# adaLN of layer 0 from stationary float32 weight blocks, with the first projection chunk beside it

## The chip, the cores and the metric

The kernel runs on one core of a Trainium2 chip. The metric is device time in microseconds (us) of one execution. The engines are TensorE (PE in the rows; PEld is its weight load), VectorE (DVE), ScalarE (ACT), GpSimd (POOL) and SyncE (SP, which here only issues transfers).

## What is computed

One inference step of a two-layer backbone, in float32: 512 latent tokens and 128 context tokens, model width 2048. What matters for the change is the head of layer 0:

```python
def ada_modulate(x, cond, w_ada, b_ada, norm_g):
    mod = jax.nn.silu(cond) @ w_ada + b_ada          # (2048) @ (2048, 6144)
    shift, scale, gate = jnp.split(mod[:, None, :], 3, axis=-1)
    h = rms_norm(x, norm_g) * (1 + scale) + shift
    return h, gate
...
z = h @ w_in                                         # first projection of the layer
```

There are two condition vectors, c for the latent tokens and c_ctx for the context tokens. Shift and scale of layer 0 need the first 4096 columns of w_ada0, 33.6 MB, for a product with two rows. The projections then multiply all 640 tokens with w_in0.

## The kernel before

A weight chunk is 2048 x 512 and comes in 8 units of 256 x 512 (512 KB), through a ring of four landing buffers w_raw (RAW = 4), issued on SyncE's queue by load_chunk (L299). Full precision comes from splitting: ScalarE casts a 128 x 512 tile to w_hi (float32r, split_hi, L720), VectorE subtracts to give w_lo (split_lo, L1072), in rings of four. SyncE refills a landing buffer when w_lo has been made from it (wait at L297). A projection tile (L533) is, for each of five token tiles, three products of 128 x 512: hT_hi with w_hi, hT_hi with w_lo, hT_lo with w_hi. They add up over 16 tiles kt in five banks of PSUM, which ScalarE then copies to stage (evacuate, L738).

The order at the start is this. Eighteen small loads (L309 to L321) fetch the condition vectors, norms, biases and tables, as rows; ten transposes on TensorE (L604 to L607) turn them into columns (vcol, bsT, ws_t). Then eight chunks of w_ada0 go through the same ring and the same splits: ada_products (L553) keeps four columns of the condition (two vectors, high and low part, in cst) stationary and streams w_hi and w_lo; VectorE copies the four result rows (L1095), and ada_finish (L562) turns them into columns of modcol by small products, with the row block stationary and two columns moving. Meanwhile GpSimd loads x row tile by row tile and ScalarE sums its squares (square_x, L796).

After the last chunk VectorE computes the row norms, and x is loaded again in four column blocks, slot(F, b). For each tile kt the feed is: scale a block by the norm (feed_block, L1156), five transposes on TensorE (feed_turn, L512), scale and shift (L1181) to h5, cast to hT_hi on ScalarE (feed_hi, L757), subtract to hT_lo on VectorE (feed_lo, L1166). In project_chunk the turns run FEED = 3 tiles ahead of the products. From the second chunk (C_L0 + 1) on, adaLN of layer 1 is summed on VectorE (ada_tile) and finished by sum_finish (L576): eight float32 products with a block of ada_sum stationary and one column moving.

All waits are written by hand as semaphore counts, and each engine runs its own list in order.

Of the kernel before, what the change touches and what calls it, by code (L numbers as in the profile page):

```python
# [14 lines left out]
F32 = mybir.dt.float32  # L15
# [6 lines left out]
P = 128  # L22
# [15 lines left out]
N_SETUP = 6 + 3 + 3 + 4 + 2  # L38
# [3 lines left out]
C_ADA0 = 0  # L42
C_L0 = 8
C_P0 = 11
C_O0 = 19
C_L1 = 23
C_O1 = 39
C_END = 43
# [43 lines left out]
def kernel_program(nc, a, outs):  # L92
# [4 lines left out]
    with ctx:  # L97
# [17 lines left out]
        consts = sb("consts", [P, 258])  # L115
        ident = consts[:, 0:128]
        ones = consts[:, 128:256]
        sel_col = consts[0:4, 256:258]
        vcol = sb("vcol", [P, P])
        cst = sb("cst", [P, KT * 4 + P], F32R)  # L120
        ada_sum = sb("ada_sum", [P, 2, NC])
        modrow = ada_sum[0:4, 0, :]
        cond = sb("cond", [P, 32])
        modcol = [sb(f"modcol{l}", [P, 32, 2]) for l in range(2)]
# [25 lines left out]
        area = work[:, :].rearrange("p (a n) -> p a n", a=3)  # L150
        lam4 = area[:, 1, 1024:1280].rearrange("p (n d) -> p n d", n=4)
# [17 lines left out]

        sp_bufs = [stage[:, 0:4, :].rearrange("p t n -> p (t n)"), work[:, 0:D]]  # L170
        h5 = work[:, 5120:5120 + NTOK]
        junk = wT[0][:, 0:2, :].rearrange("p k q -> p (k q)")
# [40 lines left out]
        mod_ready = sem("mod_ready")  # L213
        setup_in = sem("setup_in")
        setup_pe = sem("setup_pe")
        setup_act = sem("setup_act")
        setup_dve = sem("setup_dve")
        xt_in = sem("xt_in")
# [63 lines left out]
        def _(sp):  # L282
# [10 lines left out]
            def load_chunk(c, name, col, first=False, ada=None, tail=None):  # L293

                for i in range(UNITS):
                    if not first or i >= RAW:
                        sp.wait_ge(w_lo_ready, c * KT + (2 * i + 2 - 2 * RAW))  # L297
                        sp.sem_inc(raw_taken, 1)
                    sp.dma_start(w_raw[:, i % RAW, :, :], unit(name, i)[:, :, bass.ds(col, NC)]).then_inc(  # L299
                        w_landed[i % RAW], 16)  # L300
                    if i < 2 and tail is not None:
                        load_ada(tail, (12 + 2 * i, 13 + 2 * i))
                    if i >= 2 and ada is not None:
                        load_ada(ada, (2 * i - 4, 2 * i - 3))

            rows = [("c", 0, 16, "o (r d) -> (o r) d"), ("c_ctx", 16, 16, "(r d) -> r d"),
                    ("norm_g0", 32, 16, "(r d) -> r d"), ("norm_g1", 48, 16, "(r d) -> r d")]
            for name, at, n, how in rows:
                sp.dma_start(area[at:at + n, 0, 0:P], a[name].rearrange(how, d=P)).then_inc(setup_in, 16)  # L309
            for l in range(2):  # L310
                sp.dma_start(area[64 + 32 * l:96 + 32 * l, 0, 0:P],
                             a[f"b_ada{l}"][0:2 * D].rearrange("(r d) -> r d", d=P)).then_inc(setup_in, 16)
            sp.dma_start(consts[:, :], a["layout"][:, 0:258]).then_inc(setup_in, 16)
            sp.dma_start(rope_c[:, :], a["rope"][0, 0]).then_inc(setup_in, 16)
            sp.dma_start(rope_s[:, :], a["rope"][0, 1]).then_inc(setup_in, 16)
            for t, name in ((gq, "q_norm_g0"), (gk, "k_norm_g0"), (gsub, "subln_g1")):
                sp.dma_start(t[:, :], a[name].unsqueeze(0).to_broadcast([P, P])).then_inc(setup_in, 16)
            for n, name in enumerate(("lambda_q1", "lambda_k1", "lambda_q2", "lambda_k2")):
                sp.dma_start(lam4[:, n, :], a[name].unsqueeze(0).to_broadcast([P, 64])).then_inc(setup_in, 16)
            sp.dma_start(area[0:8, 0, P:2 * P], a["b_s0"]).then_inc(setup_in, 16)  # L320
            sp.dma_start(area[:, 1, 0:1024].rearrange("p (g q) -> p g q", g=8),  # L321
                         a["w_s0"].rearrange("g p q -> p g q")).then_inc(setup_in, 16)

            load_chunk(0, "w_ada0", 0, first=True)
            with sp.Fori(1, 8) as i:
                load_chunk(i, "w_ada0", i * NC)
# [6 lines left out]
            load_chunk(C_L0, "w_in0", 4096)  # L333
# [45 lines left out]
        def slot(F, b):  # L379

            return blk[(b + (F == 2)) % 2]

# [11 lines left out]
        def attention_pe(pe, L, h, order=None, tiles=()):  # L394
# [45 lines left out]
            for kind in order or L.order:  # L440
# [26 lines left out]
                elif kind == "S":  # L467
                    if n == 0:
                        pe.wait_ge(s.t_free, h * NF + 4)
                        if L.n == 0:  # L470
                            pe.wait_ge(mod_free, 17 if isinstance(h, int) and h == 7 else h + 11)
# [30 lines left out]
        def _(pe):  # L502
            def feed_turn(F, kt):
# [7 lines left out]
                for t in range(TT):  # L511
                    last = nc.tensor.transpose(ps[:, TURN + t // TS, t % TS * P:(t % TS + 1) * P],  # L512
                                               slot(F, kt // 4)[:, t, kt % 4 * P:(kt % 4 + 1) * P], ident)
                last.then_inc(turn_ready, 1)

            def project_chunk(c, n, step=None, F=None):
# [6 lines left out]
                for kt in range(KT):  # L523
                    if F is not None:
                        if kt + FEED < KT:
                            feed_turn(F, kt + FEED)
                        pe.wait_ge(turn_free, 16 * F + kt + 1)
                    pe.wait_ge(w_lo_ready, c * KT + (kt + 1))
                    for t in range(TT):
                        if kt == 0:  # L530
                            pe.wait_ge(acc_free, n * 5 + (t + 1))
                        for i, (x, w) in enumerate(((hT_hi, w_hi), (hT_hi, w_lo), (hT_lo, w_hi))):
                            last = nc.tensor.matmul(ps[:, t, :], x[:, kt, t * P:(t + 1) * P], w[:, kt % RING, :],  # L533
                                                    start=(kt == 0 and i == 0), stop=(kt == KT - 1 and i == 2))
                        if kt == KT - 1:
                            last.then_inc(acc_ready, 1)
                        elif t == TT - 1:
                            last.then_inc(w_used, 1)
                        if step is not None:
                            step(kt * TT + t)  # L540

            def ada_products(c, n, before=None):

                if not isinstance(n, int) or n > 0:
                    pe.wait_ge(row_ready, n)
                for kt in range(KT):
                    if kt == 2 and before is not None:
                        ada_finish(before)  # L550
                    pe.wait_ge(w_lo_ready, c * KT + (kt + 1))
                    for i, w in enumerate((w_hi, w_lo)):
                        last = nc.tensor.matmul(ps[:, MOD, :], cst[:, kt * 4:kt * 4 + P], w[:, kt % RING, :],  # L553
                                                start=(kt == 0 and i == 0), stop=(kt == KT - 1 and i == 1))
                    last.then_inc(*((acc_ready, 5) if kt == KT - 1 else (w_used, 1)))

            def ada_finish(n):

                pe.wait_ge(row_ready, n + 1)
                pe.wait_ge(mod_free, n + 1)  # L560
                for k in range(4):
                    last = nc.tensor.matmul(ps[:, MOD_ROWS[0], 2 * k:2 * k + 2], modrow[:, k * P:(k + 1) * P],  # L562
                                            sel_col, start=True, stop=True)
                last.then_inc(mod_ready, 1)
# [38 lines left out]
            pe.wait_ge(setup_in, 16 * N_SETUP)  # L603
            nc.tensor.transpose(ps[:, 7, 0:P], area[:, 0, 0:P], ident)  # L604
            nc.tensor.transpose(ps[:, 7, P:P + 8], area[0:8, 0, P:2 * P], ident[0:8, 0:8])
            for g in range(8):
                last = nc.tensor.transpose(ps[:, 5 + g // 4, (g % 4) * P:(g % 4 + 1) * P],  # L607
                                           area[:, 1, g * P:(g + 1) * P], ident)
            last.then_inc(setup_pe, 1)
            pe.wait_ge(setup_dve, 1)  # L610
            ada_products(0, 0)
            with pe.Fori(1, 8) as i:
                ada_products(i, i, before=i - 1)
            ada_finish(7)

            project_chunk(C_L0, 0, F=0)
            project_chunk(C_L0 + 1, 1)
            project_chunk(C_L0 + 2, 2, finish_at(2, 8, False))

            def pair0(i, pace, order=None, tiles=(), ada=True):  # L620
# [3 lines left out]
                project_chunk(i + C_P0, i + 3, finish_at(2, i + 9, False, step) if ada else step)  # L624
# [10 lines left out]
            sum_finish(16, True)  # L635
            pe.wait_ge(mod_free, 18)
            project_chunk(C_O0, 11, F=1)
            with pe.Fori(1, 4) as j:
                project_chunk(j + C_O0, j + 11, finish_at(72, j + 16, True))
# [15 lines left out]
            sum_finish(20, True)  # L655
            pe.wait_ge(mod_free, 22)
            project_chunk(C_O1, 31, F=3)
            with pe.Fori(1, 4) as j:
                project_chunk(j + C_O1, j + 31, finish_at(72, j + 20, True))
# [55 lines left out]
        def _(act):  # L715
            def split_hi(c, kt):
                i = kt // 2
                act.wait_ge(w_landed[i % RAW], c * 16 * (UNITS // RAW) + 16 * (i // RAW + 1))
                wait_slot_used(act, c, kt)
                nc.scalar.copy(w_hi[:, kt % RING, :], w_raw[:, i % RAW, kt % 2, :]).then_inc(w_hi_ready, 1)  # L720
# [1025 lines left out]
```

## Time and profile before

| | |
|---|---|
| median of 3 timed runs | 2848.95 us (2845.6 to 2851.0) |
| profiled execution | 2847.76 us |
| its span | 2846.2 us |
| TensorE busy | 2586.5 us (91% of the span) |
| VectorE, ScalarE, GpSimd busy | 62%, 30%, 15% |
| bytes moved by DMA | 400.72 MB, mean 141 GB/s |
| mean granted TensorE clock | 0.96 of full |

Busy time of TensorE is that of pipelined products whose ends are modelled; where the pace of a product matters, it is read as the distance from one start to the next. In the tables of stretches PEclk is the granted clock: 1.00 is 2.4 GHz, 0.50 is 1.2 GHz. At the very start of a trace, before the first recorded change, 1.00 stands there too, and the pace of the products tells the clock. The prediction rests on the rows further below.

### The profile page before, as it was taken

The page shows a single profiled execution, that of the slowest core. Times are in us where ns is not written, and L with a number is a line of the kernel's source. Part 1 is how long each engine was busy: PE and PEld are TensorE (multiplying, and loading weights), DVE is VectorE, ACT ScalarE, POOL GpSimd, SP SyncE. Part 2 cuts the span into 40 slices and gives each one's busy share as a digit, 9 for nine tenths or more (in the row PEclk, how much of TensorE's full clock was granted, in tenths as well). Part 3 has the DMA queues.
Part 4 walks back from the last instruction along what each step waited for, and adds up shares of the span by engine and source line. Part 5 has one row for each costly group of instructions (what it writes and reads, how often), then busy time and mean ns, then how long its engine had stood idle before and what let it go on. Part 6 is the DMA issues. An engine that isn't in the chain of part 4 may idle for free.

```text
span 2846.2 us, 38995 instructions
## 1 busy us (share of the span) xinstructions
PE 2586.5 (91%) x12050; PEld 2050.7 (72%) x12050; DVE 1776.5 (62%) x3260; ACT 867.0 (30%) x1767; POOL 426.9 (15%) x483
## 2 busy tenths in 40 slices
PE   4779999998888979979999999999999999988995
PEld 3458877787766858868877777777777777766884
DVE  4665777777778546766445555565656555554675
ACT  4532223232222222223223333333333333322221
POOL 0000211122221110000021212121222211001001
PEclk9789999999999989989999999999999999998998
DMA  7844544444433365553432222222222222236555
GB/s 251 294 157 148 183 135 146 158 151 161 155 127 124 131 239 190 177 192 129 155 99 91 84 67 90 91 90 88 74 90 90 92 93 90 88 112 214 181 192 213
DMA packets 167001, 400.72 MB, mean 141 GB/s; under 512 B 14984, under 2 KB 16656, under 8 KB 161616
## 3 DMA queue, kind: packets, MB, share of 16 engines
q1 hardware_dynamic: 133152, 249.08, 27.3%
q0 software_dynamic: 33712, 149.96, 15.0%
q8 instruction: 67, 1.10, 0.2%
q14 instruction: 70, 0.57, 0.1%
HBM read 338.17 MB, written 63.18 MB: 141 GB/s over the span
## 4 chain that ended last, share of the span: by engine, by line
PE 68%; DVE 14%; DVEq 6%; DMA 4%; issue 4%; ACT 2%; POOL 0%; SPq 0%; ACTq 0%; POOLq 0%
PE ps L533 53%; PE ps L420 5%; DVE w_lo L1072 3%; PE ps L411 3%; PE ps L429 3%; DMA w_raw<-in_w_ada_dram 2%; DVEq L1099 2%; ACT w_hi L720 1%; DVE small L954 1%; DVE work L971 1%; DMA stage<-z 1%; PE ps L512 1%; DVEq L1161 1%; PE ps L553 1%; DVE work L1181 1%
## 5 line engine op out<-in xcount | busy, mean ns | idle before, releaser
L533 PE MATMUL ps<-w_hi,hT_hi 128*128 128x512 f32 x2800 | 1163.9, 416 | 14.2 <-issue 7.5
L533 PE MATMUL ps<-w_hi,hT_lo 128*128 128x512 f32 x2800 | 1107.3, 395 | 0.0
L533 PE MATMUL ps<-w_lo,hT_hi 128*128 128x512 f32 x2800 | 1106.1, 395 | 0.0
L1072 DVE TENSOR_TENSOR w_lo<-w_raw,w_hi 128x512 fp32r<-128x512 f32 x688 | 490.2, 719 | 407.2 <-ACT w_hi L720 392.8
L533 PEld LDWEIGHTS ps<-w_hi,hT_hi 128*128 128x128 f32 x2800 | 535.1, 191 | 137.7 <-issue 37.8
L533 PEld LDWEIGHTS ps<-w_hi,hT_lo 128*128 128x128 f32 x2800 | 533.3, 190 | 118.9
L533 PEld LDWEIGHTS ps<-w_lo,hT_hi 128*128 128x128 f32 x2800 | 535.7, 191 | 91.7 <-issue 1.4
L720 ACT CAST w_hi<-w_raw 128x512 fp32r<-128x512 f32 x688 | 421.1, 620 | 506.4 <-PE ps L533 440.3
L1106 DVE SCALAR_TENSOR_TENSOR ada_sum<-w_raw,cond,ada_sum 128x512 f32<-128x512 f32 x480 | 366.8, 805 | 37.7 <-issue 10.8
L681 ACT ACTIVATE work<-ps,small 128x640 f32<-128x640 f32 (+1 forms) x192 | 139.0, 724 | 579.9 <-DVE small L957 579.8
L954 DVE TENSOR_REDUCE small<-ps 128x1 f32<-128x640 f32 (+1 forms) x200 | 143.7, 718 | 106.0 <-PE ps L420 96.4
L411 PE MATMUL ps<-consts,work 128*128 128x128 f32 x744 | 125.3, 286 | 36.3 <-DVE work L971 16.6
L947 DVE TENSOR_TENSOR wT_lo<-ps,wT_hi 128x512 fp32r<-128x512 f32 (+2 forms) x168 | 93.5, 556 | 101.8 <-ACT wT_hi L670 100.3
L411 PEld LDWEIGHTS ps<-consts,work 128*128 128x128 f32 x744 | 91.4, 145 | 89.1 <-DVE work L971 23.4
L670 ACT CAST wT_hi<-ps 128x512 fp32r<-128x512 f32 (+2 forms) x168 | 80.3, 478 | 240.8 <-PE ps L411 239.9
L420 PE MATMUL ps<-kT_hi,qT_hi 64*128 64x320 f32 (+1 forms) x360 | 123.5, 343 | 6.6 <-ACT work L681 6.6
L512 PE MATMUL ps<-consts,work 128*128 128x128 f32 x320 | 56.9, 318 | 72.1 <-DVEq L1161 53.6
L420 PEld LDWEIGHTS ps<-kT_hi,qT_hi 64*128 64x128 f32 (+1 forms) x360 | 66.3, 184 | 65.7 <-issue 47.4
L420 PE MATMUL ps<-kT_hi,qT_lo 64*128 64x320 f32 (+1 forms) x360 | 108.9, 302 | 0.0
L420 PE MATMUL ps<-kT_lo,qT_hi 64*128 64x320 f32 (+1 forms) x360 | 108.6, 302 | 0.0
L553 PE MATMUL ps<-w_hi,cst 128*128 128x512 f32 x128 | 69.1, 540 | 42.5 <-DVE w_lo L1072 34.5
L512 PEld LDWEIGHTS ps<-consts,work 128*128 128x128 f32 x320 | 43.9, 162 | 88.5 <-DVEq L1161 34.5
(173 smaller groups left out, 2242.0 us busy)
## 6 DMA issues: line engine op xcount, KB each, us to landing
w_raw<-in_w_in_dram SPq DMA_DIRECT2D x216, 512.0 KB, 3.8
w_raw<-in_w_ada_dram SPq DMA_DIRECT2D x256, 256.0 KB, 3.0
z<-stage POOLq DMA_DIRECT2D x27, 1280.0 KB, 5.2
w_raw<-in_w_ada_dram SPq DMA_DIRECT2D x64, 512.0 KB, 5.1
w_raw<-in_w_out_dram SPq DMA_DIRECT2D x64, 512.0 KB, 4.2
work<-z POOLq DMA_DIRECT2D x72, 320.0 KB, 3.8
work<-in_x_sample_dram POOLq DMA_DIRECT2D x12, 1024.0 KB, 5.9
work<-o POOLq DMA_DIRECT2D x8, 1280.0 KB, 8.0
```

The costliest lines, as they stand in the source:

```text
L411: last = nc.tensor.transpose(ps[:, TURN, n * P:(n + 1) * P], src, ident)
L420: last = nc.tensor.matmul(ps[:, SC + b, 0:w], qT[x][r0:r0 + L.dk, q0:q0 + P], kT[y][r0:r0 + L.dk, k0:k0 + w], start=(i == 0), stop=(i == 2))
L429: last = nc.tensor.matmul(ps[:, TURN, 0:width], vv[x][:, vt, :], wT[y][:, k, 0:width], start=(k == 0 and i == 0), stop=(k == len(tiles) - ...
L512: last = nc.tensor.transpose(ps[:, TURN + t // TS, t % TS * P:(t % TS + 1) * P], slot(F, kt // 4)[:, t, kt % 4 * P:(kt % 4 + 1) * P], ident)
L533: last = nc.tensor.matmul(ps[:, t, :], x[:, kt, t * P:(t + 1) * P], w[:, kt % RING, :], start=(kt == 0 and i == 0), stop=(kt == KT - 1 and ...
L553: last = nc.tensor.matmul(ps[:, MOD, :], cst[:, kt * 4:kt * 4 + P], w[:, kt % RING, :], start=(kt == 0 and i == 0), stop=(kt == KT - 1 and ...
L681: nc.scalar.activation(dst if src.ndim == 2 else dst.rearrange("p (b w) -> p b w", b=2), src, ACT.Exp, bias=small[:, 20 + m:21 + m], scale ...
L720: nc.scalar.copy(w_hi[:, kt % RING, :], w_raw[:, i % RAW, kt % 2, :]).then_inc(w_hi_ready, 1)
L947: last_op = nc.vector.tensor_tensor(lo, ps[:, TURN, c0:c1], hi.bitcast(F32), ALU.subtract)
L954: nc.vector.tensor_reduce(small[:, 22 + m:23 + m], src, AX_X if src.ndim == 2 else mybir.AxisListType.XY, ALU.max)
L1072: nc.vector.tensor_tensor(w_lo[:, kt % RING, :], w_raw[:, i % RAW, kt % 2, :], w_hi[:, kt % RING, :].bitcast(F32), ALU.subtract).then_inc( ...
L1106: last = nc.vector.scalar_tensor_tensor(ada_sum[:, k, :], w, c, ada_sum[:, k, :], ALU.mult, ALU.add)
```

## The change

- The host prepares the condition vectors, norms and biases as columns (one load, vcol, on its own semaphore columns_in), and the transposed spatial bias and weights. The setup transposes on TensorE are gone. The other eleven setup loads go out one by one behind the weight units.
- w_ada0 is no longer split. For each landed unit, TensorE reads eight 128 x 128 float32 blocks of w_raw as the stationary operand, with the two condition columns moving, and adds columns of shift and scale up in one bank (ada0_unit). 64 units in all; VectorE reads columns for four tiles at a time (ada0_columns).
- The eight units of the first projection chunk (w_in0 at column 4096) are mixed into the order of loads (FIRST), and its turns and tiles into TensorE's order (beside): the first turn behind unit 15, the first tile behind unit 19, then a tile every four units; tiles 11 to 15 come behind the last unit.
- x is loaded once, in four column blocks that all stay (two in blk, one in stage, one in ada_raw and rope_a); ScalarE takes the squares of 20 pieces of 512 columns.
- Before it loads the second chunk, SyncE waits until all units are taken and all 16 turns are done.
- From there on only counts of chunks and semaphores change.

The core of the diff:

```diff
+N_ADA0 = 64
+W_UNIT_AFTER = {16: (0,), 24: (1,), 32: (2,), 40: (3,), 48: (4,), 56: (5,), 60: (6,), 64: (7,)}
+FIRST = [x for u in range(N_ADA0) for x in [("ada", u)] + [("w", j) for j in W_UNIT_AFTER.get(u + 1, ())]]
...
+            for n, (kind, u) in enumerate(FIRST):
+                if n >= RAW:
+                    before, v = FIRST[n - RAW]
+                    if before == "ada":
+                        sp.wait_ge(ada0_taken, v + 1)
+                    else:
+                        sp.wait_ge(w_lo_ready, 2 * v + 2)
+                    sp.sem_inc(raw_taken, 1)
...
+                sp.dma_start(w_raw[:, n % RAW, :, :], unit(name, i)[:, :, col:col + NC]).then_inc(w_landed[n % RAW], 16)
+                if 2 <= n < 2 + len(setup):
+                    sp.dma_start(*setup[n - 2]).then_inc(setup_in, 16)
...
-            load_chunk(C_L0, "w_in0", 4096)
+            sp.wait_ge(ada0_taken, N_ADA0)
+            sp.sem_inc(raw_taken, 1)
+            sp.wait_ge(turn_ready, KT)
+            sp.sem_inc(raw_taken, 1)
             load_chunk(C_L0 + 1, "w_in0", 3072, ada=shift_scale(0))
...
-                for kt in range(KT):
-                    if kt == 2 and before is not None:
-                        ada_finish(before)
-                    pe.wait_ge(w_lo_ready, c * KT + (kt + 1))
-                    for i, w in enumerate((w_hi, w_lo)):
-                        last = nc.tensor.matmul(ps[:, MOD, :], cst[:, kt * 4:kt * 4 + P], w[:, kt % RING, :],
-                                                start=(kt == 0 and i == 0), stop=(kt == KT - 1 and i == 1))
...
+            def ada0_unit(u):
+
+                n, m = ADA_AT[u], u // UNITS % 2
+                if u > 0 and u % 16 == 0:
+                    pe.wait_ge(ada0_read, u // 16)
+                pe.wait_ge(w_landed[n % RAW], 16 * (n // RAW + 1))
+                for k in range(2):
+                    kt = u % UNITS * 2 + k
+                    for x in range(4):
+                        last = nc.tensor.matmul(ps[:, MOD_ROWS[0], m * 8 + 2 * x:m * 8 + 2 * x + 2],
+                                                w_raw[:, n % RAW, k, x * P:(x + 1) * P], cond2[:, kt, :],
+                                                start=(kt == 0 and x == 0), stop=(kt == KT - 1 and x == 3))
+                last.then_inc(ada0_taken, 1)
...
+            beside = {}
+            for b in range(4):
+                beside[16 * b + 14 + 2 * (b == 0)] = [("turn", 4 * b)]
+            for b in range(3):
+                for x in range(4):
+                    beside.setdefault(16 * b + 20 + 4 * x, []).append(("project", 4 * b + x))
+                    if x > 0:
+                        beside[16 * b + 14 + 4 * x] = [("turn", 4 * b + x)]
+            beside[N_ADA0] += [x for k in (12, 13, 14) for x in (("turn", k + 1), ("project", k))] + [("project", 15)]
+
             pe.wait_ge(setup_dve, 1)
+            for u in range(N_ADA0):
+                ada0_unit(u)
+                for kind, kt in beside.get(u + 1, ()):
+                    if kind == "project":
+                        project_tile(C_L0, 0, kt, F=0)
+                        continue
+                    if kt == 0:
+                        pe.wait_ge(setup_in, 16 * N_SETUP)
+                    feed_turn(0, kt)
...
+            def ada0_columns(b):
+
+                dve.wait_ge(ada0_taken, 16 * b + 16)
+                for m in range(2):
+                    at = 4 * b + 16 * m
+                    last = nc.vector.tensor_tensor(modcol[0][:, at:at + 4, :],
+                                                   ps[:, MOD_ROWS[0], m * 8:m * 8 + 8].rearrange("p (k c) -> p k c", c=2),
+                                                   vcol[:, 64 + at:68 + at].unsqueeze(2).to_broadcast([P, 4, 2]), ALU.add)
+                last.then_inc(ada0_read, 1)
...
+            dve.wait_ge(sq_done, 4 * TT)
+            row_norms(partial=True)
+            feed_block(0, 0)
...
+            for kt in range(KT):
+                if kt % 2 == 0:
+                    split_lo(C_L0, kt)
+                    split_lo(C_L0, kt + 1)
+                if kt % 4 == 0:
+                    ada0_columns(kt // 4)
+                feed_mid(0, kt)
+                feed_lo(0, kt)
+                if kt % 4 == 1 and kt < 12:
+                    feed_block(0, kt // 4 + 1)
...
+            for b in range(4):
+                cols = slice(b * NC, (b + 1) * NC)
+                at = (blk[0], blk[1], stage, ada_raw)[b]
+                pool.dma_start(at[:, 0:TS, :], x0[0][:, :, cols]).then_inc(x0_in[b], 16)
+                pool.dma_start(block_tile(0, b, TS), x0[1][:, cols]).then_inc(x0_in[b], 16)
```

## Rows read from the trace of the kernel before

**Rows 1.** Busy time by stretch: start:end, length, then each engine, clock, DMA.
```profile
core 0: us, PE busy (x) PEld busy (x) DVE busy (x) ACT busy (x) POOL busy (x), PEclk, DMA share, GB/s
100.00:150.00 50.00, 32.72 (x97) 20.25 (x96) 29.14 (x47) 26.84 (x45) 2.57 (x4) 0.78 0.84 286
200.00:240.00 40.00, 38.42 (x188) 31.34 (x188) 27.41 (x47) 12.16 (x20) 0.71 (x2) 1.00 0.37 113
```
**Rows 2.** Chain of waits, 40 to 52 us: start, length, what it was.
```profile
43.25 7.89 DMA w_raw<-in_w_ada_dram
51.23 0.63 ACT w_hi L720
51.88 0.70 DVE w_lo L1072
```
**Rows 3.** Waits of SyncE's queue, 0 to 165 us: total, times, longest.
```profile
SPq L298 <- DVE w_lo L1072: 106.1, 65, 12.1
```
**Rows 4.** SyncE's issues in order of time, 0 to 30 us: start, length.
```profile
1.00 0.39 SPq L309 DMA_DIRECT2D work<-in_c_dram  x1
...
9.87 20.39 SPq L299 DMA_DIRECT2D w_raw<-in_w_ada_dram  x7
```
**Rows 5.** TensorE and ScalarE in order of time in the first projection chunk.
```profile
180.86 0.78 PE L533 MATMUL ps<-w_hi,hT_hi 128*128 128x512 f32 x1
...
182.72 0.45 PE L533 MATMUL ps<-w_lo,hT_hi 128*128 128x512 f32 x1
...
190.13 0.71 PE L512 MATMUL ps<-consts,work 128*128 128x128 f32 x5
...
194.12 0.71 PE L512 MATMUL ps<-consts,work 128*128 128x128 f32 x5
...
243.79 3.25 ACT L738 COPY stage<-ps 128x512 f32<-128x512 f32 x5 [3.46 <-PE ps L533]
```
**Rows 6.** TensorE in order of time: small products and transposes, and what follows.
```profile
18.65 1.97 PE L607 MATMUL ps<-consts,work 128*128 128x128 f32 x8
...
133.73 1.86 PE L562 MATMUL ps<-consts,ada_sum 4*128 4x2 f32 x8
135.52 0.80 PE L553 MATMUL ps<-w_hi,cst 128*128 128x512 f32 x1
...
302.70 1.84 PE L576 MATMUL ps<-consts,ada_sum 128*128 128x1 f32 x16
```
**Rows 7.** TensorE in order of time around two finishing steps of layer 1.
```profile
509.10 0.40 PE L533 MATMUL ps<-w_hi,hT_lo 128*128 128x512 f32 x1
510.27 1.95 PE L576 MATMUL ps<-consts,ada_sum 128*128 128x1 f32 x16 [0.78 <-DVEq L1110]
512.08 0.48 PE L533 MATMUL ps<-w_hi,hT_hi 128*128 128x512 f32 x1
...
586.13 0.40 PE L533 MATMUL ps<-w_hi,hT_lo 128*128 128x512 f32 x1
587.21 1.96 PE L576 MATMUL ps<-consts,ada_sum 128*128 128x1 f32 x16 [0.69 <-DVEq L1110]
589.03 0.78 PE L533 MATMUL ps<-w_hi,hT_hi 128*128 128x512 f32 x1
```
**Rows 8.** TensorE in order of time behind the first of these steps.
```profile
514.22 0.63 PE L533 MATMUL ps<-w_lo,hT_hi 128*128 128x512 f32 x1
...
516.78 0.63 PE L533 MATMUL ps<-w_lo,hT_hi 128*128 128x512 f32 x1
517.21 0.45 PE L533 MATMUL ps<-w_hi,hT_lo 128*128 128x512 f32 x1
```
**Rows 9.** Busy time by stretch, columns as in rows 1.
```profile
134.00:136.00 2.00, 2.00 (x9) 1.98 (x10) 0.46 (x3) 0.45 (x1) 0.00 (x0) 0.50 0.89 286
136.00:138.00 2.00, 2.00 (x6) 1.52 (x6) 1.24 (x3) 0.98 (x2) 0.00 (x0) 0.50 0.21 60
138.00:140.00 2.00, 2.00 (x9) 1.31 (x8) 1.68 (x4) 1.76 (x4) 0.00 (x0) 0.89 0.76 246
```
**Rows 10.** Transfers of w_ada0 (0 to 250 us) and squares of x (0 to 165 us).
```profile
w_raw<-in_w_ada_dram SPq DMA_DIRECT2D x64, 512.0 KB, 5.1
...
L796 ACT ACTIVATE stage<-work 128x2048 f32<-128x2048 f32 x5 | 9.6, 1914 | 1.1 <-issue 1.1
```

## What the change will do to the time, and why

> **What bounds the kernel now.** I read the table of busy times by stretch first, because the change touches only the first tenth of the span. Between 100 and 150 us the DMA engines are busy 0.84 of the time at 286 GB/s while TensorE, VectorE and ScalarE all have idle time; by 200 to 240 us DMA has fallen to 0.37 and TensorE is busy 38.42 of 40 us [rows 1]. So there are two stages: the adaLN product of layer 0, which is bound by transfers, and the first projection chunk, which is bound by TensorE.
>
> The chain of waits says how the first of them goes round: a 512 KB transfer of w_ada0 (7.89 us of waiting), then ScalarE's cast to w_hi (0.63), then VectorE's subtraction to w_lo (0.70), then the next transfer [rows 2]. SyncE's queue waited 106.1 us in all for that subtraction, since a landing buffer is refilled only when w_lo has been made from it [rows 3]. The stage starts late as well: the first w_ada0 transfer is issued at 9.87 us, behind the setup loads that begin at 1.00 [rows 4].
>
> The end of the stage that the change touches is the first copy that empties the first projection chunk, at 243.79 us [rows 5]. Everything behind it (2846.2 - 243.8 = 2602.4 us) has the same instructions after the change. So the forecast is: where will that copy stand? The profiled execution took 2847.8 us, of which the span is 2846.2; it lies 1.2 us under the median of the three timed runs (2848.95), and I add to the profiled execution.
>
> **What the change takes away.** The 128 casts and 128 subtractions of w_ada0 and the 256 streaming products fall away, with the transposes of the setup; x is read once (5.2 MB less). What is left to transfer before the first chunk can end is 33.6 MB of w_ada0, 4.2 MB of w_in0, 5.2 MB of x and 1.6 MB of setup, 44.6 MB. At the 286 GB/s of the adaLN stage this is 156 us [rows 1]. If transfers were still the bound, the stage would end some 80 us earlier. They are not, and the reason is TensorE.
>
> **What it adds on TensorE, unit by unit.** Now each landed 512 KB unit is read as eight 128x128 float32 blocks, each as the stationary operand with only two moving columns. A float32 product of this kind leaves two records, two loads of the array: the eight products of the finishing step at 302.70 are 16 records [rows 6]. The time of such a product is the load's, not the columns'. At the low clock (1.2 GHz), eight loads from 133.73 to the next instruction at 135.52 took 1.79 us, 0.22 each; the eight 128-row transposes at 18.65 go at about the same pace, 1.97 us with the tail of the last [rows 6]. At the full clock (2.4 GHz) 16 loads took 1.82 us from 587.21 to 589.03, 0.11 each [rows 7]. A unit of 16 loads is therefore 3.5 us at the low clock and 1.76 at the full one. There are 64 units.
>
> The first projection chunk costs TensorE what it did: 16 tiles of 15 products. At the low clock a 128x512 product goes every 0.427 us (514.22 to 516.78 is six of them), 6.4 us a tile [rows 8]. At the full clock a tile with its five transposes goes every 3.99 us [rows 5], of which five loads of 0.11 are the transposes (0.55) and 3.44 the tile. At the low clock the transposes are 5 x 0.22 = 1.1.
>
> All of it on one in-order engine: at the low clock 64 x 3.5 + 16 x 6.4 + 16 x 1.1 = 344 us, at the full clock 64 x 1.76 + 16 x 3.44 + 16 x 0.55 = 176.5 us. Both are above the 156 us of the transfers, so TensorE is the bound, and the clock decides between 176 and 344. One us at the full clock does 1.95 us of low-clock work and so saves 0.95.
>
> **Which clock.** What matters is what the engine did before its clock rose or fell. Dense products ended at 509.5; from 510.27 came 16 one-column products, each on freshly loaded weights, then three dense products; by 514.2 the clock had fallen, and dense products go 0.43 apart [rows 7, 8]. The same happened around 587.21: dense products end at 586.5, 16 loads without a gap, and at 589.03 a product takes 0.78 instead of 0.48 [rows 7]. In both places the engine was idle for no more than 0.8 us at a time. From 134 to 138 us the engine was busy all the time at the low clock; that time began with weight loads, and the clock rose only in 138 to 140, near 3 us of dense products later [rows 9]. Idleness is not what lowered the clock here: loads with few columns don't hold it.
>
> The Trainium skill says otherwise in its practical rule ("TensorE: Matmul & The Clock Gate", section "Why this matters for your kernels"): keep TensorE busy without idle gaps and it stays at the full clock. By that rule the new loop, in which TensorE hardly idles, would run at the full clock; [rows 7, 9] speak against it, and the time it would give is the first rival below.
>
> **The sum.** TensorE starts when the condition columns are there. The one load that they need is now the first issue, at 1.0 us, the first unit of weights is issued right behind it, and such a unit takes 5.1 us to land [rows 4, 10]; with the tanh and two short VectorE steps in that time I put the start at 7 us (5 to 10).
>
> Units 0 to 19 and two turns have no dense work among them: all low. Then eleven times the same round: a tile of dense products, four units, one turn. In each the clock rises once. A dense burst at the low clock raised it after 1.9 to some 3.4 us (180.86 to 182.7; from before 514.2 to 517.2) [rows 5, 8], so of 6.4 us some 3 to 4.5 are left and are done in 1.5 to 2.2 us at the full clock; after the burst it held for 2.5 us (586.5 to 589) to 4.7 us (509.5 to 514.2, with a little dense work among it) [rows 7]. That is 4.0 to 6.9 us at the full clock in each round; I take 4.95, nearer to the low end, since the 2.5 us case is the one with loads alone. At the end tile 11 and, without units, tiles 12 to 15 with three turns follow: 1.75 + 4 x 3.44 + 3 x 0.55 = 17.2 us at the full clock. Together 11 x 4.95 + 17.2 = 71.6 us, which saves 68: 344 - 68 = 276 us. The chunk ends at 7 + 276 = 283 us, and the copy begins about 2 us before the end (the last bank's products), at 281. Against 243.8 this is 37.2 us later: 2847.8 + 37.2 = 2885 us. With 4.0 us a round it is 2895, with 6.9 it is 2865.
>
> **What I cost at nothing, and its cover.** ScalarE's squares of x come as 20 pieces; five of four times the size took 1.9 us each [rows 10], so the 20 need some 10 to 16 us. The first turn stands behind 16 low units, at 7 + 56 = 63 us, and covers them, the row norms and the first scaled block; at the full clock it would stand at 35 and might wait up to 10 us. The setup loads are strung between the first units, and TensorE waits for all twelve before the first turn; the last goes out with unit 13, near 45 us, under the same cover. TensorE also waits for VectorE to read the columns at units 16, 32 and 48; a tile or turn lies between, so below 1 us each. VectorE's and ScalarE's splits of w_in0 take a landing buffer longer than a unit does; a unit arrives in 5.1 us and four buffers give 10 us of low-clock work. SyncE's load of the second chunk now waits for the last turn; behind that turn stand two tiles, 6.9 us, against 5.1 + 0.6 + 0.7 us for landing, cast and subtraction [rows 2, 10]: from 0 to 4 us. A stall in any of these adds, so I let the range reach 10 us beyond the upper sum. The pool queue's 8 loads of x only lose waits.
>
> **Rivals.** First, the other sign: loads do count as work and the clock stays at 2.4 GHz once it has risen. Then the copy stands at 7 + 176.5 - 2 = 181.5 us, 62 us earlier: 2786 us, or 2796 if x or the transfers hold it up. The point from which this side wins is 111 us at the full clock instead of 71.6 (8.5 us a round). For it speaks that TensorE is never idle; against it the falls of [rows 7]. I give it 0.09.
> Second, rounds in which the clock is held for about 8.5 us: the loss and the gain cancel, 2842 to 2854 us; 0.04.
> Third, the bursts come too split to raise the clock at all between the units: only the tail is fast, 344 - 16 = 328 us, the copy at 333, 2937 us. Against it: every dense burst of 6 us in the rows raised the clock [rows 5, 8]. 0.05.
> Fourth, the clock as forecast, but the feed is late (norms, ring of four buffers, second chunk), 15 to 30 us more: 2900 to 2915; 0.07.
> That the change doesn't do what it says is no case of its own: the order on TensorE is written out.
>
> **How the numbers follow.** Forecast 2885, chance 0.75 for 2862 to 2905. The range 2862 to 2908 holds it with part of the fourth rival. A measurement here tells apart about 0.2%, 5.7 us; faster by more: 0.09; within: 0.04; slower: 0.87.
>
> **What would show it.** Right: the granted clock low from the start to about 75 us, then rising and falling once in each round of 15 to 18 us; a unit of 16 loads at 3.4 to 3.5 us when low; TensorE busy throughout; DMA at some 150 GB/s; the first copy near 281 us; everything behind it shifted and otherwise alike. Wrong: full clock during long runs of units (then faster by 60 us), or TensorE idle ahead of turns, tiles or units.

## The result, and the profile after

The changed kernel takes 2888.11 us (median of four, 2886.45 to 2891.84) against 2847.27 us before: 1.0144 times as long, 95% interval 1.0129 to 1.0159. The prediction was 2885 us. The profiled execution took 2886.8 us, its span is 2885.3.

The end of the changed stage is the first copy out of the first projection chunk. It stood at 243.79 us [rows 5]; ScalarE in order of time shows it after the change:

```profile
281.99 2.52 ACT L767 COPY stage<-ps 128x512 f32<-128x512 f32 x5
```

It comes 38.2 us later, and the span is 39.1 us longer. Nearly all of the loss is therefore made in the first tenth of the execution, and what lies behind does not give it back.

Busy times by stretch (columns as in [rows 1]) show what replaced the stage that was bound by transfers. The last row reaches from the first recorded rise of the clock to the end of the chunk.

```profile
20.00:40.00 20.00, 17.23 (x80) 17.05 (x81) 0.00 (x0) 8.97 (x26) 0.00 (x0) 1.00 0.90 316
100.00:150.00 50.00, 50.00 (x252) 46.60 (x251) 9.55 (x19) 3.31 (x5) 0.00 (x0) 0.64 0.49 147
150.00:200.00 50.00, 50.00 (x250) 46.34 (x250) 6.50 (x10) 3.73 (x6) 0.00 (x0) 0.64 0.45 132
...
85.40:283.90 198.50, 198.50 (x1006) 183.04 (x1006) 42.73 (x77) 20.89 (x35) 0.00 (x0) 0.68 0.44 135
```

DMA fell from a share of 0.84 to below 0.5, VectorE from 29 us of 50 to less than 10, and TensorE is busy for every one of the 50 us, at a clock of 0.64 of full. (In the first row the 1.00 stands ahead of the first recorded change; the pace below tells that the clock was low.) TensorE in order of time, through one round:

```profile
28.05 32.16 PE L579 MATMUL ps<-cond,w_raw 128*128 128x2 f32 x150 [0.57 <-DMA w_raw<-in_w_ada_dram]
...
65.61 1.31 PE L536 MATMUL ps<-consts,work 128*128 128x128 f32 x5
66.71 6.83 PE L579 MATMUL ps<-cond,w_raw 128*128 128x2 f32 x32
73.40 1.31 PE L536 MATMUL ps<-consts,work 128*128 128x128 f32 x5
74.50 6.83 PE L579 MATMUL ps<-cond,w_raw 128*128 128x2 f32 x32
81.19 0.77 PE L549 MATMUL ps<-w_hi,hT_hi 128*128 128x512 f32 x1
...
84.74 0.63 PE L549 MATMUL ps<-w_hi,hT_lo 128*128 128x512 f32 x1
85.17 0.50 PE L549 MATMUL ps<-w_hi,hT_hi 128*128 128x512 f32 x1
85.51 0.39 PE L549 MATMUL ps<-w_lo,hT_hi 128*128 128x512 f32 x1
...
86.67 4.85 PE L579 MATMUL ps<-cond,w_raw 128*128 128x2 f32 x32
91.38 1.31 PE L536 MATMUL ps<-consts,work 128*128 128x128 f32 x5
92.48 6.83 PE L579 MATMUL ps<-cond,w_raw 128*128 128x2 f32 x32
99.16 0.77 PE L549 MATMUL ps<-w_hi,hT_hi 128*128 128x512 f32 x1
```

L579 are the loads of the units, L536 the transposes, L549 the dense tile. Two units (32 loads) take 6.7 us, 0.21 us a load, until a dense burst has run for 4 us; then products go 0.23 apart instead of 0.43, the next two units take 4.7 us, and by the transposes at 91.38 the clock is low again. TensorE never pauses: the round from 81.19 to 99.16 has no idle time in it.

### The profile page after: what moved, and what is told of

It reads as the page before. It is cut to its first block, busy times and chain, and to the rows that moved or that the text cites. A ratio compares the mean times of both kernels' runs of the same rounds, so it can differ in the third digit from the quotient of the medians.

```text
span 2885.3 us, 39472 instructions
## 1 busy us (share of the span) xinstructions
PE 2686.6 (93%) x12744; PEld 2184.9 (76%) x12744; DVE 1691.8 (59%) x3121; ACT 797.0 (28%) x1666; POOL 425.8 (15%) x478
## 4 chain that ended last, share of the span: by engine, by line
PE 73%; DVE 13%; DVEq 6%; issue 3%; DMA 2%; ACT 2%; POOL 0%; ACTq 0%; SPq 0%; POOLq 0%
PE ps L549 53%; PE ps L579 6%; PE ps L444 5%; PE ps L435 3%; DVE w_lo L1092 3%; PE ps L453 3%; DVEq L1115 2%; DVE small L975 2%; PE ps L536 1%; DVE work L992 1%; ACT w_hi L749 1%; DMA stage<-z 1%; DMA w_raw<-in_w_ada_dram 1%; DVEq L1196 1%; DVE ada_sum L1122 1%
## 5 line engine op out<-in xcount | busy, mean ns | idle before, releaser
L549 PE MATMUL ps<-w_hi,hT_hi 128*128 128x512 f32 x2800 | 1174.5, 419 | 16.2 <-DVE w_lo L1092 9.3
L549 PE MATMUL ps<-w_hi,hT_lo 128*128 128x512 f32 x2800 | 1115.8, 399 | 2.0 <-issue 2.0
L549 PE MATMUL ps<-w_lo,hT_hi 128*128 128x512 f32 x2800 | 1113.7, 398 | 0.0
L549 PEld LDWEIGHTS ps<-w_hi,hT_hi 128*128 128x128 f32 x2800 | 541.6, 193 | 140.9 <-issue 37.7
L1092 DVE TENSOR_TENSOR w_lo<-w_raw,w_hi 128x512 fp32r<-128x512 f32 x560 | 406.3, 727 | 410.2 <-ACT w_hi L749 392.4
L549 PEld LDWEIGHTS ps<-w_hi,hT_lo 128*128 128x128 f32 x2800 | 538.3, 192 | 124.5 <-issue 3.4
L549 PEld LDWEIGHTS ps<-w_lo,hT_hi 128*128 128x128 f32 x2800 | 541.7, 193 | 92.8 <-issue 1.4
L749 ACT CAST w_hi<-w_raw 128x512 fp32r<-128x512 f32 x560 | 346.2, 621 | 532.6 <-PE ps L549 437.0
L1122 DVE SCALAR_TENSOR_TENSOR ada_sum<-w_raw,cond,ada_sum 128x512 f32<-128x512 f32 x480 | 365.9, 803 | 35.2 <-issue 10.2
L579 PEld LDWEIGHTS ps<-cond,w_raw 128*128 128x128 f32 x1024 | 185.5, 283 | 11.7 <-issue 5.9
L579 PE MATMUL ps<-cond,w_raw 128*128 128x2 f32 x1024 | 183.7, 315 | 10.5 <-DMA w_raw<-in_w_ada_dram 10.5
L435 PE MATMUL ps<-consts,work 128*128 128x128 f32 x744 | 125.3, 286 | 38.3 <-DVE work L992 17.0
L435 PEld LDWEIGHTS ps<-consts,work 128*128 128x128 f32 x744 | 91.4, 144 | 90.3 <-DVE work L992 23.7
L1484 POOL DMA_DIRECT2D z<-stage x27 | 15.3, 566 | 778.6 <-ACTq L770 590.8
```

What stands on the lines that cost most here:

```text
L435: last = nc.tensor.transpose(ps[:, TURN, n * P:(n + 1) * P], src, ident)
L579: last = nc.tensor.matmul(ps[:, MOD_ROWS[0], m * 8 + 2 * x:m * 8 + 2 * x + 2], w_raw[:, n % RAW, k, x * P:(x + 1) * P], cond2[:, kt, :], s ...
L749: nc.scalar.copy(w_hi[:, kt % RING, :], w_raw[:, w_at(c, kt), kt % 2, :]).then_inc(w_hi_ready, 1)
L1092: nc.vector.tensor_tensor(w_lo[:, kt % RING, :], w_raw[:, w_at(c, kt), kt % 2, :], w_hi[:, kt % RING, :].bitcast(F32), ALU.subtract).then_ ...
L1122: last = nc.vector.scalar_tensor_tensor(ada_sum[:, k, :], w, c, ada_sum[:, k, :], ALU.mult, ALU.add)
```

## Experiments

All of them change the kernel after the change. The first copy of the first chunk, from each one's profile, is the measure that later stages don't blur; before it stood at 243.79 and after the change at 281.99.

### More columns moving on each block

Theory: TensorE's clock falls while it does loads with two moving columns each, busy or not. Rivals: the stage waits for transfers or the feed and the clock follows from that; or the work of the products sets the pace. Here the stationary blocks, the loads, the transfers and the order are the same, but 128 columns move instead of two.

```diff
-        cond = sb("cond", [P, 32])
+        COLS = 128
+        cond = sb("cond", [P, 96 + COLS])
...
-                        last = nc.tensor.matmul(ps[:, MOD_ROWS[0], m * 8 + 2 * x:m * 8 + 2 * x + 2],
-                                                w_raw[:, n % RAW, k, x * P:(x + 1) * P], cond2[:, kt, :],
+                        at = 32 * (m * 4 + x)
+                        width = COLS + 96 if kt == 0 and x == 0 else COLS
+                        last = nc.tensor.matmul(ps[:, MOD_ROWS[0], at:at + width],
+                                                w_raw[:, n % RAW, k, x * P:(x + 1) * P],
+                                                cond[:, 2 * kt:2 * kt + width],
```

The columns behind the 32 of the condition are zeros. Results stand 32 columns apart in the bank, so that the columns of later tiles which a product drags along fall between the results that VectorE reads.

> Each product on a block of w_raw moves 128 columns instead of two (the two condition columns and 126 others, zeros or columns whose results nobody reads); the loads, the transfers and the order stay. Theory (loads with two columns do not hold TensorE's clock): the clock stays at 2.4 GHz through the units, 16 loads of a unit take 1.8 to 2.0 us instead of 3.4, the first copy of the first chunk comes at 185 to 205 us instead of 282, the time is 2790 to 2812 us. Rival 1 (the stage waits for transfers or for the feed, and the clock only follows): the copy stays within 5 us of 282, 2880 to 2893 us. Rival 2 (columns only add work): units longer than 3.4 us, slower than 2893 us.

Measured: 2813.84 us (2808.73 to 2816.56), 0.9881 of before (0.9862 to 0.9900). Faster than both kernels. TensorE in order of time:

```profile
6.14 7.58 PE L582 MATMUL ps<-cond,w_raw 128*128 128x224 f32 x48 [6.14 <-DMA w_raw<-in_w_ada_dram]
...
50.93 0.74 PE L537 MATMUL ps<-consts,work 128*128 128x128 f32 x5 [1.25 <-DVEq L1200]
52.67 5.62 PE L582 MATMUL ps<-cond,w_raw 128*128 128x224 f32 x32 [1.00 <-DVE modcol L1145]
...
65.68 3.73 PE L582 MATMUL ps<-cond,w_raw 128*128 128x128 f32 x32
69.25 0.71 PE L537 MATMUL ps<-consts,work 128*128 128x128 f32 x5
69.80 3.74 PE L582 MATMUL ps<-cond,w_raw 128*128 128x128 f32 x32
```

The first copy, on ScalarE in order of time:

```profile
202.43 2.60 ACT L771 COPY stage<-ps 128x512 f32<-128x512 f32 x5
```

Busy time by stretch, columns as in [rows 1]:

```profile
60.00:200.00 140.00, 140.00 (x1018) 130.71 (x1017) 43.89 (x82) 18.69 (x29) 0.00 (x0) 1.00 0.60 190
```

Two units take 3.57 us instead of 6.7, the clock is 1.00 from 60 to 200 us, and the copy comes 79.6 us earlier than with two columns: 64 times more columns, less time. Both rivals fall. (A row that merges products shows the width of its first; only the first product of a column chunk is wider than 128.) The time is 2 us above the range that was written for it, though the copy at 202.4 is inside its own. Three things eat the gain. In the first 50 us, where x and the weights come together, TensorE waits for landed units, as its waits show (total, times, longest):

```profile
PE ps L582 <- DMA w_raw<-in_w_ada_dram: 15.6, 6, 6.1
```

Around the first turn it waits 2.25 us more for VectorE, and behind these waits the clock was low once more: the two units from 52.67 take 5.5 us. So 128 columns held the clock where TensorE did not wait, and behind waits it fell for a while. And of the 41.4 us by which the copy is ahead of the kernel before, this execution keeps 31.2 at the end of the span; most of the rest goes in layer 1, in code that is the same. In the other kernels the distance to before also wanders there, by 3 to 7 us; what sets it was not followed.

With 64 columns the edit is the same but for the number.

> As with 128 columns, but 64. Theory: between the two; once a dense tile has raised the clock it may hold through the units, while the first 16 units stay at 1.2 GHz: the copy at 200 to 240 us, 2805 to 2845 us; if 64 are too few to hold it, as after, 2880 to 2893. Rival 1 (transfers or feed): within 5 us of after.

Measured: 2828.51 us (2825.72 to 2831.31), 0.9938 of before (0.9915 to 0.9962); the copy at 214.82. TensorE in order of time:

```profile
28.41 37.91 PE L582 MATMUL ps<-cond,w_raw 128*128 128x64 f32 x176 [0.55 <-DMA w_raw<-in_w_ada_dram]
66.11 1.27 PE L537 MATMUL ps<-consts,work 128*128 128x128 f32 x5
67.18 4.46 PE L582 MATMUL ps<-cond,w_raw 128*128 128x160 f32 x32
71.48 0.72 PE L537 MATMUL ps<-consts,work 128*128 128x128 f32 x5
72.03 3.68 PE L582 MATMUL ps<-cond,w_raw 128*128 128x64 f32 x32
```

Busy time by stretch:

```profile
80.00:200.00 120.00, 120.00 (x912) 113.36 (x912) 33.54 (x63) 14.27 (x23) 0.00 (x0) 1.00 0.66 207
```

The first 16 units go at the low clock, as with two columns: the last 176 of their loads follow each other without a gap, 0.214 us apart. The clock rises in the units right behind the first turn (32 loads in 4.3 us, between the 6.8 of the low clock and the 3.5 of the full one), not at the first dense tile as the expectation had it, and then holds through all the rest. So loads with 64 columns had not raised the clock in those 38 us, but held it once it was up. What raised it is not shown: no run separates the turn from the loads behind it.

With 256 columns:

> 256 columns move for each block. Theory: the clock is full as with 128, but a product on 256 float32 columns takes about twice as long as one on 128 (0.21 instead of 0.11 us), so a unit is 3.4 us again although the clock is high: the copy at 280 to 305 us. Rival (the load alone sets the pace, columns stream beside it): a unit of 1.8 us, the copy near 202 as with 128.

Measured: 2901.29 us, one execution; the copy at 295.16. TensorE in order of time:

```profile
110.44 7.07 PE L582 MATMUL ps<-cond,w_raw 128*128 128x256 f32 x32
```

Busy time by stretch:

```profile
60.00:280.00 220.00, 220.00 (x1038) 190.10 (x1037) 41.08 (x79) 16.40 (x26) 0.00 (x0) 1.00 0.43 132
```

The clock is full from 60 to 280 us, yet two units take some 7 us: now the columns set the pace, 0.22 us for each record of 256. A full clock is worth nothing if it is bought with that much extra streaming. Between the two ends, the 128 columns fit under the load of a block, at 0.11 us.

### Fewer loads

```diff
-                    for x in range(4):
+                    for x in range(4 if k == 1 and kt == KT - 1 or k == 0 and kt == 0 else 1):
```

> Leaves out part of the computation: of the eight blocks of a unit TensorE reads two (all but the first and last units of a column chunk), so shift and scale are wrong; all transfers and all other work stay. Theory: a unit is 4 loads, 0.9 us at the low clock, TensorE's sum at the low clock falls from 344 to 180 us and transfers become the bound at 156 us or a little more: the copy at 165 to 185 us, 2770 to 2792 us. Rival 1 (transfers, the ring of four buffers or the feed set the pace already): the copy stays above 260 us.

Measured: 2771.77 us (2771.27 to 2772.26), 0.9739 of before (0.9718 to 0.9759); the copy at 172.13. Busy time by stretch:

```profile
20.00:150.00 130.00, 104.99 (x549) 92.35 (x549) 44.68 (x98) 25.66 (x52) 0.00 (x0) 0.93 0.86 294
```

TensorE's waits (total, times, longest):

```profile
PE ps L579 <- DMA w_raw<-in_w_ada_dram: 37.6, 22, 5.8
```

With about a quarter of the loads the transfers are the bound again: DMA's share is 0.86 at 294 GB/s, and TensorE waits 37.6 us for landed units, where it waited 10.5 us after the change. The ring of four buffers, the feed and the order of transfers can thus end the stage 110 us earlier than it ends after the change. The prediction's floor for the transfers was 156 us.

### The dense tiles cut otherwise

All units first, then the chunk:

```diff
-W_UNIT_AFTER = {16: (0,), 24: (1,), 32: (2,), 40: (3,), 48: (4,), 56: (5,), 60: (6,), 64: (7,)}
+W_UNIT_AFTER = {64: tuple(range(8))}
...
+            beside[N_ADA0] = [("turn", 0)] + [x for k in range(15) for x in (("turn", k + 1), ("project", k))] + [("project", 15)]
...
+            for b in range(4):
+                ada0_columns(b)
             for kt in range(KT):
```

> The first projection chunk no longer stands beside the units: all 64 units first, then 16 turns and tiles, with the chunk's weights loaded last. Theory: 64 units at 1.2 GHz end near 6 + 5 + 64 x 3.41 = 229 us, the tiles follow at 3.99 us each with the first at the low clock, the copy at 294 to 302 us, 2899 to 2908 us: beside the units the chunk was worth some 12 to 20 us. Rival (mixing loads and dense tiles is what breaks the clock, so the mixed order costs): the copy before 282, 2888 us or less.

Measured: 2905.93 us (2903.55 to 2908.31), 1.0210 of before (1.0187 to 1.0233); the copy at 301.59, 19.6 us after that of the changed kernel. Busy time: 200 us of nothing but loads.

```profile
28.00:228.00 200.00, 199.01 (x932) 198.75 (x932) 6.57 (x33) 4.22 (x11) 0.00 (x0) 1.00 0.54 161
```

932 loads in 199 us are 0.213 each, the low clock from end to end (the 1.00 stands again ahead of the first recorded change), with TensorE 99.5% busy. Mixing is not what breaks the clock; it lends the units some of the full clock that the tiles raise.

If each burst raises the clock once, it matters how the dense work is cut. Two tiles together behind every eight units:

```diff
-                    beside.setdefault(16 * b + 20 + 4 * x, []).append(("project", 4 * b + x))
+                    beside.setdefault(16 * b + 24 + 8 * (x // 2), []).append(("project", 4 * b + x))
```

> Two columns again; only the order on TensorE changes: two dense tiles together behind every eight units instead of one behind every four. Theory (each dense burst raises the clock once, and it falls again in the units that follow): six bursts instead of twelve, so fewer stretches at 2.4 GHz after a burst; about 63 us at the full clock up to the end of the first chunk instead of 72, the copy at 287 to 297 us, 2893 to 2903 us. Rival (only the sum of dense work counts, not how it is cut): the copy within 3 us of 282, 2884 to 2892 us.

Measured: 2902.98 us (2899.31 to 2905.83), 1.0201 of before (1.0184 to 1.0218); the copy at 294.77. Then each tile cut into nine and six products, two units between them (tiles start at 16 * b + 18 + 4 * x, behind the turn of the same place, and run this in the middle):

```diff
+            def two_units(slot):
+                if slot % TT == 2:
+                    for u in (next(units), next(units)):
+                        ada0_unit(u)
```

> Two columns; each dense tile is cut into nine and six products with two units between them. Theory: a burst is now 3.8 and 2.6 us long at the low clock, and the clock rose 2 to 4 us into a burst, so it rises in some bursts only and mostly when the burst is over: some 62 us at the full clock instead of 72, the copy at 283 to 300 us, 2888 to 2906 us. Rival (only the sum counts): the copy within 3 us of 282.

Measured: 2894.91 us (2893.89 to 2895.93), 1.0177 of before (1.0156 to 1.0197); the copy at 290.44. Busy time of the pairs, from the first recorded rise of the clock to the end of the chunk:

```profile
102.00:296.80 194.80, 194.80 (x933) 182.61 (x932) 39.47 (x72) 19.16 (x32) 0.00 (x0) 0.65 0.39 124
```

The same for the halves:

```profile
76.50:292.50 216.00, 216.00 (x1045) 197.40 (x1044) 45.53 (x83) 21.48 (x36) 0.00 (x0) 0.64 0.41 129
```

A granted clock of 0.65 over 194.8 us is (2 x 0.65 - 1) x 194.8 = 58 us at the full clock, 0.64 over 216 us is 60 us; after the change 0.68 over 198.5 us is 71 us. The clock is given to two places, so each of the three is good to some 2 us. With the same loads, products and transfers, some 13 and 11 us less at the full clock go with a copy that is 12.8 and 8.5 us later. The rival, that only the sum of dense work counts, falls.

## Why the prediction was right

**What bounds the kernel.** The move of the bound from transfers to TensorE came as told: TensorE is busy throughout, and the runs with 128 columns and with a quarter of the loads show that transfers and feed had room for an end 80 to 110 us earlier.

**The price of a unit.** Said: 0.22 us a load at the low clock, 3.5 us a unit; measured 0.213 (150 records from 28.05 to 59.85 us), 3.41 us. At the full clock 1.76 us were said, 3.5 for two units; at that clock two units take 3.47 us with two columns (the round from 99.30 below) and 3.57 with 128. A turn at the low clock, 1.1 us said, is 65.61 to 66.71, as said. So the four-row and one-column products of [rows 6, 7] were a fair price for blocks of 128 rows with two columns.

**The clock.** Said: low until about 75 us, then one rise and fall in each round of 15 to 18 us, 4.95 us at the full clock a round, 71.6 us with the tail. Measured: the first rise at 85.2, rounds of 14.9 to 18.0 us, 71 us at the full clock by the granted clock. This term carried the sign: at the full clock throughout the copy would have come at 181.5, at the low one throughout at 349. It was read from four places of a trace that has no such loop, and the choice inside 4.0 to 6.9 us rested on the one case in which loads alone followed the burst. That loads with two columns lose the clock was right; that the mean of a round came out so near to 4.95 was luck. Two rounds in the chain of waits after the change (start, length):

```profile
81.32 5.50 PE ps L549 x15
86.83 4.69 PE ps L579 x32
91.52 1.17 PE ps L536 x5
92.69 6.62 PE ps L579 x32
99.30 5.09 PE ps L549 x15
104.39 3.47 PE ps L579 x32
107.86 0.60 PE ps L536 x5
108.46 5.75 PE ps L579 x32
```

The rounds have two lengths, 14.9 us (five) and 18.0 (six), with the same instructions: in the short ones the full clock lasts through both units and the turn behind the tile, in the long ones it is lost within the units. By the recorded sum a tile takes 4.1 to 4.9 us; in the eleven rounds of this view it takes 4.9 to 6.3, since the clock mostly rises later in it than the 1.9 to 3.4 us of [rows 5, 8] (4 us into the tile at 81.19). An estimate from all eleven rounds gives some 1.0 us at the full clock inside a tile, where 1.5 to 2.2 were said, and some 3.9 behind it, where the choice of 4.95 had left some 3. The two misses cancel.

**The Trainium skill's rule** ("TensorE: Matmul & The Clock Gate", section "Why this matters for your kernels", keep TensorE busy without gaps) would have given the first rival, 2786 us. The run with all units first decides against its plain reading: 199 us of gapless loads at the low clock. Its aim is reached with 128 columns, where the engine is as busy as before and the clock is full.

**The start and the rest of the sum.** Said 7 us, measured 5.89; but the sum left out that the first units land beside x. TensorE's waits after the change:

```profile
PE ps L579 <- DMA w_raw<-in_w_ada_dram: 10.5, 4, 5.9
```

5.9 of these are the start itself, 4.6 us are waits for the next units. In the first 30 us x's queue (q0) moved more than that of the units and the setup (q1); packets, MB, share of the 16 DMA engines:

```profile
q1 hardware_dynamic: 3062, 4.90, 47.7%
q0 software_dynamic: 1408, 5.24, 46.9%
```

The loads were cheaper: 64 units at 0.09 us less are 5.8 us. And one us at the full clock was said to save 0.95 us, the mean over all the work, but part of it goes to tiles, which gain less (3.44 us for 6.4, 0.86 saved in each). Worked back from the chunk's end: at the low clock throughout it would have come at 5.9 + 4.6 + (64 x 3.41 + 16 x 6.4 + 16 x 1.1 = 338.2) = 348.7; it came at 283.9, so 64.8 us were saved, where 68 were said. So the start came 1.1 us early, the waits added 4.6, the loads took off 5.8 and the saving was 3.2 short: together 0.9 us late. The copy was said at 281 and came at 281.99; that the four cancel is luck too.

**The covers** held. TensorE has no idle time from 28 us on, so the squares, the norms, the setup loads (twelve of them beside the columns, not eleven as the list of the change says) and the reads of the columns cost nothing, and the second chunk's weights came in time: behind the last turn the chain of waits runs on TensorE alone, without a gap, into the second chunk.

```profile
276.45 0.55 PE ps L536 x5
277.00 13.20 PE ps L549 x58
```

**What was short.** The median is 3.1 us above the forecast: the loss in the span is 39.1 us where 37.2 were said, and the median lies 1.3 us above the profiled execution. The steps of the argument held: the bound moved to TensorE, the loads set the price of a unit, and they did not hold the clock. The sizes of several terms were off, and cancelled.

## What to carry to other kernels

Price a small product by the load of its block, and then ask at which clock it will run: here loads with two moving columns kept TensorE 99.5% busy for 199 us and left it at half speed. Look for such stretches in the trace at hand, and for what the clock did behind them, before moving work onto TensorE. Where loads can't be avoided, try columns that stream under them: here 128 cost next to nothing beyond the load (3.57 us for two units against 3.47), 256 doubled its time, and the 128 turned a loss of 1.4% into a gain of 1.2%.

## What the runs showed of the hardware

A float32 block of 128 x 128 as the stationary operand leaves two records, each 0.213 us at the low clock with 2 or 64 columns moving, and 0.11 us at the full one with 2, 64 or 128; with 256 columns a record takes 0.22 us at the full clock. Loads with two columns left the clock low for 199 us without a gap. With 64 columns the first units did not raise it, but behind the first turn it rose and held at full speed through all the later ones. With 128 columns it rose among the first units (48 loads in 7.6 us from 6.14, where the low clock takes 10.2) and was low again behind waits. That loads which left the clock low at first could go on at full speed once it had risen was written as a possibility before the run with 64 columns, and came true there.
